# One stored copy of a transposed norm instead of two: a short convolution's projection on one TensorE

### What is the reference?

```python
def short_conv_mixer(h, w_in, conv_w, w_out):        # h = modulate(rmsnorm(x, g), shift, scale)
    b_g, c_g, v = jnp.split(h @ w_in, 3, axis=-1)    # w_in: 1024 x 3072
    u = c_g * v
    z = lax.conv_general_dilated(u, conv_w[:, None, :], (1,), [(CONV_K - 1, 0)], ...)  # 3 taps, per channel
    return (b_g * z) @ w_out
```

### What does the change do?

The turned norm goes to DRAM once, unsplit. `hT` is one tensor. In pass 0 each step's `xt` (256 KB), now one of four buffers, is stored as soon as ACT has written it; `x_high` waits for the store of four steps before. In passes 1 to 3 a block is one load of 2 MB into `x_raw`, which lies in the same bytes as `x_lo`. ACT and DVE then split it, in four steps of 128x1024 each (`block_high`, `block_low`), one block ahead of PE; the first block of pass 1 is split behind the weights of pass 2. PE waits for `block_low`'s semaphore `p_lo` instead of the load's. The buffer `junk` moves to bytes of another table that is idle.

```diff
@@ buffers @@
-        x_hi, x_lo = sbs("x_hi", 2, [P, KD, HALF], F32R), sbs("x_lo", 2, [P, KD, HALF], F32R)
-        junk, xt = sb("junk", [P, D]), sbs("xt", 2, [P, HALF])
+        x_hi = sbs("x_hi", 2, [P, KD, HALF], F32R)
+        x_raw, x_lo = zip(*[core.raw_low(ctx, f"{tag}_x{s}", [P, KD, HALF]) for s in range(2)])
+        junk, xt = nc.alloc_sbuf_tensor_at(f"{tag}_junk", [P, D], F32, offset=junk_at), sbs("xt", 4, [P, HALF])
@@ SP @@
             def load(t, s):
-                for part, dst in zip(hT_view, (x_hi[s], x_lo[s])):
-                    sp.dma_start(dst[:].bitcast(F32), part[bass.ds(t, 1)].squeeze(0)).then_inc(r_ld[s], 16)
+                sp.dma_start(x_raw[s][:], hT_view[bass.ds(t, 1)].squeeze(0)).then_inc(r_ld[s], 16)
+
+            def next_rows(b):
+                sp.wait_ge(t_psum, KD * (b + 1))
+                if b + 1 < TB:
+                    for j in range(TPB):
+                        sp.dma_start(rows[j][:], x_view[TPB * (b + 1) + j]).then_inc(n_ld[j], 16)
...
             for b in range(TB):
-                sp.wait_ge(t_psum, KD * (b + 1))
-                if b + 1 < TB:
-                    for j in range(TPB):
-                        sp.dma_start(rows[j][:], x_view[TPB * (b + 1) + j]).then_inc(n_ld[j], 16)
-                sp.wait_ge(r_lo, KD * (b + 1))
-                for part, src in zip(hT_view, (x_hi[b % 2], x_lo[b % 2])):
-                    sp.dma_start(part[b], src[:].bitcast(F32)).then_inc(r_st[b % 2], 16)
+                for k in range(KD):
+                    if k == KD - 1:
+                        next_rows(b)
+                    sp.wait_ge(t_out, KD * b + k + 1)
+                    sp.dma_start(hT_view[b][:, k, :], xt[k % 4][:]).then_inc(r_st[k % 4], 16)
@@ ACT @@
-                if n >= 2:
-                    act.wait_ge(r_lo, n - 1)
-                act.activation(xt[n % 2][:], pT[n % 2][:], ACT.Identity, scale=gains[:, 0, k:k + 1],
+                if n >= 4:
+                    act.wait_ge(r_lo, n - 3)
+                    act.wait_ge(r_st[n % 4], 16 * (n // 4))
+                act.activation(xt[n % 4][:], pT[n % 2][:], ACT.Identity, scale=gains[:, 0, k:k + 1],
...
+            def block_high(i, s, ks):
+                act.wait_ge(r_ld[s], 16 * i + 16)
+                for k in ks:
+                    act.activation(x_hi[s][:, k:k + 2, :], x_raw[s][:, k:k + 2, :], ACT.Copy).then_inc(p_hi[s], 1)
...
                 if c + 1 < NC_:
                     for k in range(KD):
                         w_high(c + 1, k)
+                if c == 1:
+                    block_high(0, 0, range(0, KD, 2))
                 if c + 1 < NC_:
                     with act.Fori(0, TB // 2) as i:
                         for s in range(2):
+                            block_high((c - 1) * (TB // 2) + i + s, 1 - s, range(0, KD, 2))
                             for m in range(MC):
                                 c_copy(c * TB + 2 * i + s, m)
             for b in range((NC_ - 1) * TB, NC_ * TB):
+                if b + 1 < NC_ * TB:
+                    block_high((b + 1 - TB) // 2, (b + 1) % 2, range(0, KD, 2))
@@ PE @@
-                        pe.wait_ge(r_ld[s], 32 * ((c - 1) * (TB // 2) + i + 1))
+                        pe.wait_ge(p_lo[s], 4 * ((c - 1) * (TB // 2) + i + 1))
@@ DVE @@
+            def block_low(i, s):
+                for k in range(0, KD, 2):
+                    dve.wait_ge(p_hi[s], 4 * i + k // 2 + 1)
+                    dve.tensor_tensor(x_lo[s][:, k:k + 2, :], x_raw[s][:, k:k + 2, :], x_hi[s][:, k:k + 2, :].bitcast(F32),
+                                      ALU.subtract).then_inc(p_lo[s], 1)
...
                 Chain(dve, step, base_of(c))(dve.memset(u[0][:, :, 0:2], 0.0))
+                if c == 1:
+                    block_low(0, 0)
                 if c + 1 < NC_:
                     with dve.Fori(0, TB // 2) as i:
                         for s in range(2):
                             b = c * TB + 2 * i + s
+                            block_low((c - 1) * (TB // 2) + i + s, 1 - s)
```

More of the change, by code:

```diff
@@ L2027, in _, with conv_in @@
                                          op0=ALU.mult, op1=ALU.mult).then_inc(hn_ready, 1)
-def conv_in(core, ident, tag, x_dram, norm_g, mod_row, w_in, conv_w, hT_dram, z_dram, w_next, n_raw, n_lo, n_hi, next_at):
+def conv_in(core, ident, tag, x_dram, norm_g, mod_row, w_in, conv_w, hT_dram, z_dram, w_next, n_raw, n_lo, n_hi, next_at, junk_at):
     nc = core.nc
@@ L2047, in conv_in @@
     t_psum, t_out, r_hi, r_lo = sem("xT_in_psum"), sem("xT_read"), sem("xT_hi"), sem("xT_lo")
-    r_ld, r_st = sem("r_loaded", 2), sem("r_stored", 2)
+    r_ld, r_st = sem("r_loaded", 2), sem("r_stored", 4)
+    p_hi, p_lo = sem("block_hi", 2), sem("block_lo", 2)
     mm, c_out, used, step = sem("bank"), sem("c_out"), sem("banks_read"), sem("dve_step")
@@ L2074, in conv_in @@
         x_view = x_dram[0:T, :].rearrange("(n p) d -> n p d", p=P)
-        hT_view = [part.rearrange("(k p) (n f) -> n p k f", p=P, f=HALF) for part in hT_dram]
+        hT_view = hT_dram.rearrange("(k p) (n f) -> n p k f", p=P, f=HALF)
         next_view = w_next.rearrange("(k p) n -> k p n", p=P)
@@ L2092, in _ @@
             for b in range(TB):
-                sp.wait_ge(t_psum, KD * (b + 1))
-                if b + 1 < TB:
-                    for j in range(TPB):
-                        sp.dma_start(rows[j][:], x_view[TPB * (b + 1) + j]).then_inc(n_ld[j], 16)
-                sp.wait_ge(r_lo, KD * (b + 1))
-                for part, src in zip(hT_view, (x_hi[b % 2], x_lo[b % 2])):
-                    sp.dma_start(part[b], src[:].bitcast(F32)).then_inc(r_st[b % 2], 16)
+                for k in range(KD):
[3 more added lines that the diff above has]
+                    sp.dma_start(hT_view[b][:, k, :], xt[k % 4][:]).then_inc(r_st[k % 4], 16)
                 if b == 0:
                     weights(1)
-            for s in range(2):
-                sp.wait_ge(r_st[s], 32 * (TB // 2))
+            for s in range(4):
+                sp.wait_ge(r_st[s], 16 * (KD // 4) * TB)
             for s in range(2):
@@ L2144, in x_high @@
                     act.wait_ge(mm, GROUPS * (b - 1))
-                    act.wait_ge(r_st[b % 2], 32 * (b // 2))
-                act.activation(x_hi[b % 2][:, k, :], xt[n % 2][:], ACT.Copy).then_inc(r_hi, 1)
+                act.activation(x_hi[b % 2][:, k, :], xt[n % 4][:], ACT.Copy).then_inc(r_hi, 1)
+            def block_high(i, s, ks):
+                act.wait_ge(r_ld[s], 16 * i + 16)
+                for k in ks:
+                    act.activation(x_hi[s][:, k:k + 2, :], x_raw[s][:, k:k + 2, :], ACT.Copy).then_inc(p_hi[s], 1)
             def c_copy(b, m):
@@ L2276, in x_low @@
                 dve.wait_ge(r_hi, n + 1)
-                dve.tensor_tensor(x_lo[b % 2][:, k, :], xt[n % 2][:], x_hi[b % 2][:, k, :].bitcast(F32), ALU.subtract) \
+                dve.tensor_tensor(x_lo[b % 2][:, k, :], xt[n % 4][:], x_hi[b % 2][:, k, :].bitcast(F32), ALU.subtract) \
                    .then_inc(r_lo, 1)
+            def block_low(i, s):
[3 more added lines that the diff above has]
+                                      ALU.subtract).then_inc(p_lo[s], 1)
             def taps_of(c, b, s, m, q):
@@ L2348, in _ @@
                 b = c * TB + n
+                if n + 1 < TB:
+                    block_low((b + 1 - TB) // 2, (n + 1) % 2)
                 for m in range(MC):
@@ L2366, in program @@
     y, hn, zT = dram("y", [T, D]), dram("hn", [T, D]), dram("zT", [D, T])
-    hT = [dram(f"hT_{part}", [D, T]) for part in ("hi", "lo")]
+    hT = dram("hT", [D, T])
     x1, partial = dram("x1", [T + P, D]), dram("mod_partial", [MOD // HALF, P, HALF])
@@ L2389, in program @@
         core.phase(moe, ident, "m0", 0, routes, table, *experts, partial=partial)
-        core.phase(conv_in, ident, "conv", x1, norm1_g[1:2, :], mod[1:2, :], conv_w_in, conv_w, hT, zT, conv_w_out[0], *ahead, ahead_at)
+        core.phase(conv_in, ident, "conv", x1, norm1_g[1:2, :], mod[1:2, :], conv_w_in, conv_w, hT, zT, conv_w_out[0], *ahead, ahead_at,
+                   routes.at_byte)
         core.phase(project, ident, "cout", 1, False, zT, conv_w_out[0], rows(x1[0:T, :]), norm2_g,
```

### Where does the old version spend its time?

How to read it: one execution, slowest core, us unless ns; L and a number is a source line. 1 busy time by engine, 2 the same in 40 slices (tenths; PEclk the granted TensorE clock), 3 DMA queues, 4 the chain that set the end, 5 groups by cost and what they waited for, 6 DMA issues and landing times. The chain is left out here.

```text
span 6559.1 us, 87947 instructions
## 1 busy us (share of the span) xinstructions
PE 6137.1 (94%) x29710; PEld 5069.5 (77%) x29711; DVE 3373.9 (51%) x5113; ACT 2111.8 (32%) x3549; POOL 1710.3 (26%) x1530
## 2 busy tenths in 40 slices
PE   7988988999969999999989999998996999999993
PEld 5866667888848888888868888887885888888883
DVE  5547874554445545555535322223776544556554
ACT  2225662222233434343425300000112433444434
POOL 6773325880002223232210000000000222222222
PEclk9999999999979999999999999999998999999997
DMA  4443335442226766776646534343443665777766
GB/s 158 139 137 100 104 107 190 146 151 84 84 110 184 237 177 185 208 217 199 202 108 218 193 146 163 144 170 124 153 153 131 186 193 162 218 215 232 222 197 247
DMA packets 516482, 1097.51 MB, mean 167 GB/s; under 512 B 38973, under 2 KB 116893, under 8 KB 515305
## 3 DMA queue, kind: packets, MB, share of 16 engines
q1 hardware_dynamic: 404480, 805.06, 35.4%
q0 software_dynamic: 77680, 273.07, 16.2%
q10 hardware_dynamic: 34170, 17.36, 0.9%
HBM read 833.08 MB, written 261.78 MB: 167 GB/s over the span
## 5 line engine op out<-in xcount | busy, mean ns | idle before, releaser
L1902 DVE SCALAR_TENSOR_TENSOR m_o<-m_pO,m_weight_of,m_gate 128x512 f32<-128x512 f32 x320 | 237.9, 748 | 725.0 <-PE m_pO L1661 459.6
L138 PE MATMUL conv_p<-conv_x_lo,conv_w_hi 128*128 128x512 f32 x1536 | 601.8, 392 | 0.0
L139 PE MATMUL conv_p<-conv_x_hi,conv_w_lo 128*128 128x512 f32 x1536 | 599.1, 390 | 0.0
L140 PE MATMUL conv_p<-conv_x_hi,conv_w_hi 128*128 128x512 f32 x1536 | 599.0, 390 | 0.0
L1869 DVE TENSOR_TENSOR m_w_lo<-m_w_raw,m_w_hi 128x1024 fp32r<-128x1024 f32 x512 | 596.8, 1218 | 0.1
L138 PE MATMUL m_pA<-m_w_lo,m_xT_hi 128*128 128x512 f32 x1280 | 517.7, 404 | 5.5 <-DVE m_xT_lo L1880 5.5
L1716 ACT ACTIVATE m_xT_hi<-m_pX 128x512 fp32r<-128x512 f32 x320 | 191.5, 599 | 1027.4 <-PE m_pB L140 994.2
L1570 POOL COPY m_gather_now<-m_gather_of 128x1 int32 (+1 forms) x164 | 181.7, 1108 | 1292.1 <-DMA x<-m_o,m_scatter_now 934.3
L1657 PE MATMUL m_pO<-m_w_lo,m_hT_hi 128*128 128x512 f32 x1280 | 512.8, 401 | 0.5 <-ACT m_hT_hi L1721 0.5
L1704 ACT ACTIVATE m_w_hi<-m_w_raw 128x1024 fp32r<-128x1024 f32 x512 | 506.0, 1053 | 11.6 <-DMA m_w_raw<-in_moe_w_dram 11.6
L140 PE MATMUL m_pA<-m_w_hi,m_xT_hi 128*128 128x512 f32 x1280 | 503.7, 393 | 0.0
(11 more groups left out here) (436 smaller groups left out, 12633.3 us busy)
## 6 DMA issues: line engine op xcount, KB each, us to landing
m_w_raw<-in_moe_w_dram SPq DMA_DIRECT2D x384, 1024.0 KB, 7.3
conv_x_hi<-hT_hi SPq DMA_DIRECT2D x24, 2048.0 KB, 8.6
conv_x_lo<-hT_lo SPq DMA_DIRECT2D x24, 2048.0 KB, 13.3
glu_ada<-in_ada_w_dram POOLq DMA_DIRECT2D x96, 256.0 KB, 3.1
a_x<-in_x_dram SPq DMA_DIRECT2D x32, 512.0 KB, 3.6
a_ada<-in_ada_w_dram POOLq DMA_DIRECT2D x64, 256.0 KB, 3.2
u<-a_stage POOLq DMA_DIRECT2D x8, 2048.0 KB, 13.5
s_u<-u SPq DMA_DIRECT2D x64, 256.0 KB, 2.6
```

The costliest lines, as they stand in the source:

```text
L138: pe.matmul(out, lh, rl, start=start, stop=False)
L139: pe.matmul(out, ll, rh, start=False, stop=False)
L140: return pe.matmul(out, lh, rh, start=False, stop=stop)
L1902: dve.scalar_tensor_tensor(out=ob[:, n, :], in0=pO[:, n, :], scalar=wslot[:, bass.ds(tile_, 1)], in1=gate2[:, n, :], op0=ALU.mult, op1=ALU ...
```

### How long did it take before?

| | |
|---|---|
| median of 3 runs | 6559.96 us (6558.28 to 6560.27) |
| the profiled execution, its own time | 6560.84 us |
| its span, first to last instruction | 6559.1 us |
| PE busy, whole span | 6137.1 us (94%) |
| DVE, ACT, POOL busy | 3373.9, 2111.8, 1710.3 us |
| mean granted TensorE clock | 0.969 of full speed |
| first to last product of the changed stage | 3448.8 to 4526.8 us |

### What did the forecast say?

PE was taken to bound the convolution stage, with the halved loads hidden. Terms 23.5 + 2.0 + 1.3 = 26.8 us on the profiled 6560.84 gave 6587.6, or 6586.8 against the median; range 6584 to 6592.

### Faster or slower?

About level: a run takes 0.42% more time than it did.

The changed kernel took 6587.63 us (median of 6 runs, 6582.91 to 6595.42) against 6560.44 us of the kernel before: a ratio of 1.0042, 95% interval 1.0032 to 1.0053. The forecast was 6586.8, in a range of 6584 to 6592. The profiled execution has a span of 6588.2 us and an own time of 6589.79.

What follows compares the result with a forecast made beforehand.

Steps and rivals of the forecast that it cites:

- main term: Seam of pass 0 and 1: PE waits for block 8's split, queued behind pass 2's weight splits; 23.5 us.
- two small terms: PE's slow clock after the seam's stall, 2.0 us, and block 0's later row loads, 1.3 us.
- The wait at the seam: Between pass 0 and 1, PE stands from 3743.66 to 3767.2 until block 8 is split; 23.5 us.
- the landings: At pass 1's start, pass 2's weights come 6.3 us earlier, by when block 9's two loads landed before.
- the bytes: Other estimate of the weights' gain at pass 1's start: the removed 2.10 MB at 404 GB/s, 5.2 us.
- The clock after it: Block 8's first products run slower after PE's stall; 2.0 us, between 1.7 and 4.
- Block 0's row loads: In block 0, SP's stores ahead of the row loads delay them and PE's first turn; 1.3 us (0.5 to 2).
- The terms set to 0: Hidden loads and stores, added splits in steady state, blocks 1 to 6, pass 0's store waits, later seam: 0 us.
- seam of pass 1 and 2: Blocks 16 and 17: split done at 23.6 us, half 0's banks at 27.5, wanted at 32.6; cost 0.
- (1): Rival: stores delayed in block 1, or seam of pass 1 and 2 unrelieved; 3 to 6 us more; chance 0.09.
- (2): Rival: no stall between pass 0 and 1, block 8's split done when block 7 ends; 6561.3 us; chance 0.04.
- (3): Rival: lighter DMA quickens PE or shrinks block 0's stall; 1 us gain at best; over 0.2% faster, chance 0.02.

Runs made afterwards that it cites:

- weights_first: Changed kernel with SP issuing the eight weight loads of pass 2 ahead of block 9's load; 6583.83 us, ratio 1.0035 to the kernel before.
- in_block7: Changed kernel with block 8's split made in block 7 on ACT and DVE, one block ahead; 6560.51 us, ratio 1.0003 to the kernel before.
- rows_early: in_block7 with the row loads one step earlier in SP's order, ahead of step 6's store; 6559.68 us, ratio 0.9997 to the kernel before.
- shift_new: in_block7 with PE's turning of the next block one group later in pass 0; 6552.84 us, ratio 0.9988 to the kernel before.
- shift_old: Kernel before with PE's turning of the next block one group later in pass 0, nothing of the change; 6553.6 us, ratio 0.9990.

### Why was the prediction right?

The mechanism was the forecast's, and the main term's size too. The two small terms were each off by 0.5 us, in opposite directions, so that the sum's agreement to 0.3 us is partly luck. Each is read from the profile after:

- **The wait at the seam**, 23.5 forecast, 23.8 measured. The eighth `w_high` ended 17.9 us after block 7 (forecast 17.7) and `w_low` 18.9 (18.7). The first weights came 9.9 us after block 7 instead of 16.0, so 6.1 us forward, near the landings' 6.3 and over the bytes' 5.2. The Trainium skill's 358 GB/s ("DMA: Bandwidth & Descriptors", Where 436 GB/s comes from) gave 5.9 as an estimate; the full stretches ran above it (381 GB/s here, 404 before, 409 in weights_first), so its closeness is no support for that limit here. The choice of the landings over the bytes was right for this order only: in weights_first the expectation from both missed by 1.6 us or more. The prediction doesn't say how it comes to this term's ends in its range, 22.9 and 24.9; the measured 23.8 lies between them.
- **The clock after it**, 2.0 forecast, 2.5 measured: twelve slow starts here, ten after block 0's wait in the profile before.
- **Block 0's row loads**, 1.3 forecast; the wait grew by 1.4 (5.31 against 3.89 us, the same in in_block7 and gone in rows_early). The stage shows only 0.8 of it, because fewer starts were slow after that restart (7 against 10). By the spread of block 0 in the kernels above, anything from 0.3 to 1.2 us could have been seen here.
- **The terms set to 0** held: 32.64 us for each later block, blocks 1 to 6 of 36.21 us in both kernels, no wait of the turned norm on the stores. At the seam of pass 1 and 2 DVE ended the split 24.2 us into block 16 and the first `gated` at 28.0 (forecast 23.6 and 27.5), 4.6 us before PE wanted the bank.

The sum of the three as measured, 23.8 + 2.5 + 0.8 = 27.1, is the stage's growth (1105.09 - 1077.99 = 27.10), and the two medians differ by 27.2.

Of the rivals, (1) did not happen: the small stores landed in 2.4 us at the median. Seven, the ones behind the row loads, took 6.7 to 8.5, three of them more than the 7.5 us of room that the prediction gave a store in block 0. But the step that needs such a store is the fourth of the next block, and nobody waited. (2) can't happen in this order, but it is what in_block7 makes, at 6560.5 (6561.3 was worked out for it). (3) is excluded by shift_new against shift_old, 0.01 us apart in the stage, and by block 0's wait, which grew.

### What carries over to other kernels?

When a wait on a load is turned into a wait on work that two engines do, look at what stands ahead of this work in each engine's own order, and when that can run: here the block's data lay on the chip for 40 us (landed 8.7 us after its issue at 3713.41, first subtracted from at 3764.78), behind a split of weights that nobody needed for eight blocks. The first and the last turn of a loop that runs one step ahead are the places to look at, since they are written apart. In this stage, where PE never waits on the traffic, halving it was worth nothing, while a wait that was left elsewhere (block 0's) was worth its length plus the slow restart.

### What did the runs show of the hardware that was not expected?

The slow restart costs 2.6 us after 5.7 us of idle time and 2.5 after 23.6, with products alone. In block 0, after 3.9 to 6.0 us and with eight turnings ahead of the products, the slow products cost 0.6 to 2.1 us, and not more after the longer waits. DMA traffic from idle reached 298 GB/s between 4 and 8 us after its first issue with the weights' loads first, and 348 between 2 and 6 us with a block's load first. A product's pace does not move with DMA traffic, nor with DVE busy 1.6 times and ACT 4 times as long: 226.7 ns in every kernel of this study.
